# Moving a trailing-mean pool from VectorE to GpSimd, and respacing weight write-backs, in a streaming-encoder block

### Which function is being tuned?

```python
D_MODEL, SEQ, D_FF = 1024, 4096, 2816
POOL_WINDOWS = (2, 4, 8, 16)          # on 4 channel groups of 128

def multiscale_pool(p, w_pool, pool_scale):
    pg = p.reshape(B, S, POOL_GROUPS, POOL_GROUP_DIM).astype(jnp.float32)
    c0 = jnp.concatenate([zeros, jnp.cumsum(pg, axis=1)], axis=1)
    for g, w in enumerate(POOL_WINDOWS):
        cg = c0[:, :, g]
        lag = jnp.concatenate([zeros(w - 1), cg[:, :S + 1 - w]], axis=1)
        cnt = jnp.minimum(pos, float(w))[None, :, None]
        outs.append((cg[:, 1:] - lag) / cnt - pg[:, :, g])
    mixed = jnp.stack(outs, axis=2).astype(p.dtype)
    return einsum('bsgc,gcd->bsgd', mixed, w_pool).reshape(B, S, POOL_WIDTH) * pool_scale

def token_mixing(h, mem, ...):
    q, k, v, g_out, f_low, p_in, xq, gates = split(h @ w_in)
    y_a = (rms_norm(gla_chunked(q, k, v, log_a)) * silu(g_out)) @ w_up_gla
    y_b = multiscale_pool(p_in, w_pool, pool_scale) @ w_up_pool
    y_c = memory_cross_attention(xq, rms_norm(mem), w_mem_kv) @ w_up_xattn
    merged = sum of sigmoid(gates_i) * y_i
    return merged @ w_o
```

### Which lines change?

The pool's sums go from VectorE's program to GpSimd's. There they stand behind the issue of the load that takes the slot of the pool's slab, and ahead of the wait and issue of the next load. VectorE's last step for a group, one instruction that scales and subtracts, becomes two on GpSimd; a group takes its additions, a scaling and a subtraction. TensorE's map of a group waits for GpSimd's semaphore, and the first SiLU of the output gate, which overwrites the pool's input, waits for the last group. `kept_at` gives the index of the use at which a slab is written back, in uses of that slab: one per mixer for the mixer's weights. Before, the up projection of the memory branch and its gates were written at the second use, that of the linear attention and its gates at the third, and all else of the mixer at the first. Now these are the third and the fourth, the pool's up projection, its gates and four slabs of the projection (second half of v, k, both of the output gate) the second, and the rest the first.

```diff
         def kept_at(slab):
-            if slab[0] == "up_xattn" or slab[0] == "w_in" and slab[3] >= 4112 + 2048:
-                return 1
-            if slab[0] == "up_gla" or slab[0] == "w_in" and 4112 <= slab[3] < 4112 + 1024:
+            name, _, _, c0, _ = slab
+            if name in ("w1_in", "w2_in"):
+                return 1 if c0 % DFF < (12 if name == "w1_in" else 4) * 128 else 0
+            if name == "up_gla" or name == "w_in" and 4112 <= c0 < 5136:
+                return 3
+            if name == "up_xattn" or name == "w_in" and c0 >= 6160:
                 return 2
-            if slab[0] == "w1_in" and slab[3] % DFF < 12 * 128 or slab[0] == "w2_in" and slab[3] % DFF < 4 * 128:
+            if name == "up_pool" or name == "w_in" and (c0 >= 5136 or c0 in (1536, 512, 2048, 2560)):
                 return 1
             return 0
...
         def pool_program(pool):
+            def window(u, g):
+
+                pool.wait_ge(act_done, A["p", u, g])
+                n = 16 + U
+                src = pT_ext[:, g, :]
+                for s in range(g + 1):
+                    w = 1 << s
+                    dst = (plA, plB)[s % 2]
+                    if s:
+                        pool.wait_ge(pool_done, G["window", u, g, s - 1])
+                    elif g:
+                        pool.wait_ge(pool_done, G["mixed", u, g - 1])
+                    pool.tensor_tensor(out=dst[:, 2 * w - 1:n], in0=src[:, 2 * w - 1:n], in1=src[:, w - 1:n - w],
+                                       op=ALU.add).then_inc(pool_done, G.tick("window", u, g, s))
+                    src = dst
+                pool.wait_ge(pool_done, G["window", u, g, g])
+                mean = (plB, plA)[g % 2]
+                pool.tensor_scalar(out=mean[:, 16:n], in0=src[:, 16:n], scalar1=0.5 ** (g + 1), scalar2=None,
+                                   op0=ALU.mult).then_inc(pool_done, G.tick("mean", u, g))
+                pool.wait_ge(pool_done, G["mean", u, g])
+                pool.tensor_tensor(out=mixedT[:, g, :], in0=mean[:, 16:n], in1=pT_ext[:, g, 16:n],
+                                   op=ALU.subtract).then_inc(pool_done, G.tick("mixed", u, g))
...
+            units = [i for i, slab in enumerate(plan) if slab[0] == "w_in" and slab[3] == 3088]
             for i, slab in enumerate(plan):
...
                 pool.dma_start(out=dst, in_=src).then_inc(w_in_slot[i % NSLOT], 16)
+                if i - NSLOT in units:
+                    for g in range(4):
+                        window(units.index(i - NSLOT), g)
...
                 def pool_map(g, bank):
-                    pe.wait_ge(dve_done, V["mixed", u, g])
+                    pe.wait_ge(pool_done, G["mixed", u, g])
                     mm(bk[bank][:], wpool[:, g, :], mixedT[:, g, :], True, True).then_inc(pe_done, P.tick("pm", u, g))
...
                 def silu_g(c):
                     act.wait_ge(pe_done, P["g", u, c])
+                    if c == 0:
+                        act.wait_ge(pool_done, G["mixed", u, 3])
...
-                def pool(g):
-
-                    dve.wait_ge(act_done, A["p", u, g])
...
-                        dve.tensor_tensor(out=dst[:, 2 * w - 1:n], in0=src[:, 2 * w - 1:n], in1=src[:, w - 1:n - w],
-                                          op=ALU.add).then_inc(dve_done, V.tick("window", u, g, s))
...
-                    dve.scalar_tensor_tensor(out=mixedT[:, g, :], in0=src[:, 16:n], scalar=0.5 ** (g + 1),
-                                             in1=pT_ext[:, g, 16:n], op0=ALU.mult, op1=ALU.subtract).then_inc(
-                        dve_done, V.tick("mixed", u, g))
...
                 normed(0)
-                pool(0)
                 largest(1, 3, 6)
-                pool(1)
                 normed(1)
                 scan(0)
                 scan(1)
                 largest(2, 0, 1)
-                pool(2)
                 normed(2)
                 scan(2)
                 scan(3)
                 largest(3, 2, 3)
-                pool(3)
                 normed(3)
```

More of the change, by code:

```diff
@@ L222, in emit @@
         dve_done = sem("dve_done")
+        pool_done = sem("pool_done")
+        G = Tally()
         const_in = sem("const_in")
@@ L415, in pool_program @@
         def pool_program(pool):
+            def window(u, g):
[19 more added lines that the diff above has]
+                                   op=ALU.subtract).then_inc(pool_done, G.tick("mixed", u, g))
+                if u == 0:
+                    if g:
+                        pool.wait_ge(pool_done, G["head", g - 1])
+                    else:
+                        pool.wait_ge(const_in, consts)
+                    pool.tensor_tensor(out=headf[:], in0=src[:, 16:32], in1=invc[:, g, :], op=ALU.mult).then_inc(
+                        pool_done, G.tick("head part", g))
+                    pool.wait_ge(pool_done, G["head part", g])
+                    pool.tensor_tensor(out=mixedT[:, g, 0:16], in0=headf[:], in1=pT_ext[:, g, 16:32],
+                                       op=ALU.subtract).then_inc(pool_done, G.tick("head", g))
+                    G["mixed", u, g] = G.n
+            units = [i for i, slab in enumerate(plan) if slab[0] == "w_in" and slab[3] == 3088]
             for i, slab in enumerate(plan):
@@ L1528, in normed @@
                                       op=ALU.mult).then_inc(dve_done, V.tick("P", u, b))
-                def pool(g):
-                    dve.wait_ge(act_done, A["p", u, g])
[L1533 to L1541, removed]
-                        dve.tensor_tensor(out=dst[:, 2 * w - 1:n], in0=src[:, 2 * w - 1:n], in1=src[:, w - 1:n - w],
-                                          op=ALU.add).then_inc(dve_done, V.tick("window", u, g, s))
-                        src = dst
-                    dve.wait_ge(dve_done, V["window", u, g, g])
-                    dve.scalar_tensor_tensor(out=mixedT[:, g, :], in0=src[:, 16:n], scalar=0.5 ** (g + 1),
-                                             in1=pT_ext[:, g, 16:n], op0=ALU.mult, op1=ALU.subtract).then_inc(
-                        dve_done, V.tick("mixed", u, g))
[L1549 to L1559, removed]
                 def scan(hh):
```

### What does the profiler show before the change?

One profiled execution on the slowest core, in us unless ns is written; L12 is line 12 of the kernel. 1 busy time (PEld: TensorE's weight loads), 2 busy tenths in 40 slices (PEclk: granted clock), 3 DMA queues, 4 the chain that ended last, 5 costly groups with the idle time before them and its releaser, 6 DMA issues.

```text
span 3292.3 us, 46391 instructions; the slowest of 8 cores (3259.3 to 3292.3 us)
## 1 busy us (share of the span) xinstructions
PE 3149.9 (96%) x15744; PEld 1460.6 (44%) x15744; DVE 1386.8 (42%) x2042; ACT 1213.9 (37%) x2403; POOL 238.2 (7%) x384
## 2 busy tenths in 40 slices
PE   6999899999999999999999999999999998989998
PEld 2444444444444444444444444444444444444443
DVE  2216647421421575741242266664133227575313
ACT  4115536322411463631241245553133126363313
POOL 1101000000000000000000000000000000000000
PEclk9999999999999999999999999999999999999999
DMA  8899985977873646262353353434155153434323
GB/s 167 155 211 185 186 191 110 170 178 130 213 217 103 183 116 188 97 179 83 112 185 126 127 161 120 150 110 140 64 167 173 61 170 116 157 113 154 97 80 138
DMA packets 208693, 475.92 MB, mean 145 GB/s; under 512 B 61648, under 2 KB 151888, under 8 KB 174672
## 3 DMA queue, kind: packets, MB, share of 16 engines
q0 software_dynamic: 127168, 354.61, 42.4%
q1 hardware_dynamic: 30608, 105.76, 9.6%
q10 hardware_dynamic: 50688, 12.59, 2.3%
HBM read 465.74 MB, written 72.35 MB: 163 GB/s over the span
## 4 chain that ended last, share of the span: by engine, by line
PE 76%; DMA 6%; DVE 6%; ACT 5%; issue 5%; ACTq 0%; DVEq 0%; SPq 0%; POOL 0%; POOLq 0%
PE ps L446 76%; DMA wring<-w_up_gla 2%; DVE ybuf L1542 2%; DMA wring<-ffn_w_out 2%; ACT state L1274 2%; DMA wring<-ffn_w_in 1%; ACT state L992 1%; DVE nmax L1516 1%; DVE uT L1564 1%; DVE hbuf L1347 1%; DMA xres<-x 1%; DMA y<-xres 1%; DVE state L1641 1%; ACT hbuf L1316 1%; DVE uT L1504 1%
## 5 line engine op out<-in xcount | busy, mean ns | idle before, releaser
L446 PE MATMUL ps<-hT,wring 128*128 128x512 bf16 x8704 | 1952.7, 381 | 29.9 <-ACT uT L1151 12.0
L446 PEld LDWEIGHTS ps<-hT,wring 128*128 128x128 bf16 x8704 | 846.3, 98 | 1057.3 <-issue 74.9
L446 PE MATMUL ps<-wring,uT 128*128 128x512 bf16 x3328 | 722.7, 379 | 2.4 <-DMA wring<-ffn_w_out 2.3
L1440 DVE TENSOR_TENSOR uT<-satmp,ps 128x512 bf16<-128x512 f32 x352 | 241.4, 687 | 913.7 <-PE ps L446 872.4
L1031 ACT ACTIVATE satmp<-ps 128x512 f32<-128x512 f32 x352 | 209.9, 598 | 874.7 <-PE ps L446 874.5
L446 PEld LDWEIGHTS ps<-wring,uT 128*128 128x128 bf16 x3328 | 325.0, 98 | 393.9 <-issue 4.0
L430 POOL DMA_DIRECT2D wring<-wscr x294 | 163.5, 556 | 2305.8 <-PE ps L446 2130.8
L1358 DVE TENSOR_TENSOR ybuf<-ps,gbuf 128x512 f32<-128x512 f32 x192 | 132.4, 691 | 398.2 <-ACT state L985 395.0
L985 ACT ACTIVATE state<-ps 128x512 bf16<-128x512 f32 x192 | 114.9, 598 | 469.2 <-PE ps L446 458.0
L446 PE MATMUL ps<-uT,wring 128*128 128x512 bf16 x1024 | 257.1, 384 | 16.5 <-DMA wring<-w_up_gla 13.9
L1303 ACT ACTIVATE satmp<-ps 128x512 f32<-128x512 f32 x192 | 114.0, 598 | 392.6 <-DVE uT L1674 134.3
(11 more groups left out here) (118 smaller groups left out, 1597.6 us busy)
## 6 DMA issues: line engine op xcount, KB each, us to landing
wring<-wscr POOLq DMA_DIRECT2D x220, 1024.0 KB, 6.1
wscr<-wring SPq DMA_DIRECT2D x44, 1024.0 KB, 10.0
wring<-ffn_w_in POOLq DMA_DIRECT2D x24, 1024.0 KB, 17.5
wring<-wscr POOLq DMA_DIRECT2D x46, 512.0 KB, 5.4
wring<-wscr POOLq DMA_DIRECT2D x28, 768.0 KB, 5.5
wring<-w_in POOLq DMA_DIRECT2D x20, 1024.0 KB, 23.1
xres<-x SPq DMA_DIRECT2D x32, 512.0 KB, 7.9
y<-xres SPq DMA_DIRECT2D x32, 512.0 KB, 5.9
```

Source lines behind the costliest of these rows:

```text
L446: return pe.matmul(out, lhsT=lhsT, rhs=rhs, start=start, stop=stop)
L1440: dve.tensor_tensor(out=uT[:, j, h * U:(h + 1) * U], in0=satmp[:, i % 2, :], in1=psb[(base + 2 * (i % 3) + 1) % 8][:], op=ALU.mult).then_i ...
```

### How fast was the old version?

| | |
|---|---|
| time, median of 3 runs | 3293.65 us |
| time of the profiled execution | 3293.82 us |
| its span, slowest core | 3292.3 us |
| spans of the 8 cores | 3259.3 to 3292.3 us |
| PE, matmuls | 3149.9 us busy, 96% |
| DVE (VectorE) | 1386.8 us busy, 42% |
| ACT (ScalarE) | 1213.9 us busy, 37% |
| POOL (GpSimd) | 238.2 us busy, 7%, DMA issues alone |
| DMA | 475.92 MB moved, mean 145 GB/s |
| landing of `wring<-wscr`, 1 MB in bf16 | 6.1 us median |
| landing of `wring<-w_in`, the same slab from float32 | 23.1 us median |
| landing of `wscr<-wring`, write-back of 1 MB | 10.0 us median |

### What was predicted before the run?

TensorE was taken to bound the kernel, busy nearly throughout. From 3293.7 us, 10 us came off for VectorE's relief and nothing for the write-backs, giving about 3284 us, range 3258 to 3325.

### What happened to the run time?

The edit hardly moved the run time (-0.18%).

The changed kernel's ratio to the kernel before is 0.9982 (95% interval 0.9974 to 0.999): faster by 0.18%, some 6 of 3294 us. The raw medians of 22 runs each, 3323.12 us against 3297.78 us before, point the other way because both include runs in which the cores of one die had a lower granted clock; all ratios here leave such runs out, and the profile after is read from cores 0 to 3 (granted clock 0.993 to 0.994), since cores 4 to 7 were at 0.936 to 0.943 in it. The median span of cores 0 to 3 is 3269.2 us, against 3277.1 us before.

What follows compares the result with a forecast made beforehand.

Steps and rivals of the forecast that it cites:

- the write-backs' term: Branch stages of the first four mixers: TensorE's waits for branch weights change by 8 us less to 8 us more, counted nothing.
- What VectorE's relief is worth: Middle of each mixer: at most some 16 of the 78 us taken from VectorE lie on the path.
- What the move brings of it: Middle of each mixer: about 10 us expected back over the run from taking the pool's sums off VectorE.
- That the sums fit on GpSimd: Before each mixer's first pool map: 18 GpSimd instructions at 1.2 to 1.5 us each, just in time within about 30.5 us.
- The case of 2.5 us each: GpSimd's pool sums: 45 us a mixer, 14.5 over its 30.5; TensorE stalls 116 us in all, time about 3400 us.
- That loads held back would not hurt: GpSimd's loads behind the pool's sums: two or three weight loads held back, used only after the state updates begin.

### Why the prediction had about the right total for the wrong reasons

The forecast was 10 us saved of 3294, 3284 us, in a range of 3258 to 3325; measured was a ratio of 0.9982 (0.9974 to 0.999), about 6 us saved. That the two are close is luck: the 6 us did not come from where the forecast had its 10. The main cause of the saving is the respacing of the write-backs, which the prediction had put at nothing: with it alone, and the pool left on VectorE, the kernel took 0.997 (0.9956 to 0.9985) of the time before. The pool's move, which was to bring all 10 us, brought nothing that can be measured by itself: 0.9993 (0.9979 to 1.0007). Two steps failed: GpSimd's work was taken as free for VectorE, and the write-backs' term was set to nothing. Two parts of a mixer are named below: the stretch from its first matmul to the first map of the pool, and the branch stage, from the sums of squares of the attention's output nearly to the last branch gate; their times are means over cores.

- **The write-backs.** The prediction said that stores leaving the first mixer and float32 loads entering the next three would balance. They don't quite. In the first mixer's branch stage the mean busy share of the DMA engines was 1.10 (in the 80 us that hold it on one core) and TensorE stood waiting for weights. With the write-backs respaced the share there was 0.97, and the stage fell from 72.6 us to 63.3, the length that it has in mixers which wait for no load. The later mixers took in the 14.7 MB more that the changed kernel reads from HBM (480.42 against 465.74 MB) at a smaller price: the second mixer's stage rose by 3.2 us, the third's fell by 1.5, and the fourth's rose by 2.3, with the write-backs respaced alone. The sum is 5.4 us of branch stages saved; the measured ratio would give 10, within an interval of 5 to 15 us. The term was mis-sized because TensorE's 13.9 us of waits (for the attention's up projection alone) were read as the waits for all branch weights and as a sum over the kernel, when more than half of them (7.5 us) stood in the one stage that the change empties. Such waits also show too little: with those for the other weights they came to 11.4 us in that core's first mixer, whose branch stage, 80.0 us, was 16.7 us longer than 63.3. Over half of the rest is TensorE's clock: behind waits of 2.94 and 4.52 us in that stage the granted clock was 0.5 (1.2 GHz, the lower of two levels), and eight matmuls took 3.29 and 3.57 us where 1.89 is usual, 3.1 us more in all.
- **What VectorE's relief is worth.** The prediction said that at most some 16 us of VectorE's 78 lie on the path. That was close. With the sums left out on both engines, the stretches to the pool's map, added up over the eight mixers, fell from 482.4 to 463.0 us, 19.4 us, and the kernel took 0.9961 (0.9946 to 0.9977) of the time, 13 us less (the first mixer's branch stage gave 2.5 us back).
- **What the move brings of it.** The prediction counted 10 us as received, because it took GpSimd's work as free as long as TensorE doesn't wait for it. This step failed by its mechanism. With the pool on GpSimd alone, those stretches summed to 478.9 and 475.7 us in two profiles: 12.7 to 15.9 of the 19.4 us were given back. GpSimd's instructions and VectorE's two-operand steps on SBUF held each other up: VectorE's scan of the forget gates took 1.54 to 1.78 us on average instead of 1.21, the scaling of the softmax 1.35 to 1.36 instead of 1.23. Behind them stand the maxima, the exponentials and the evacuations that TensorE waits for: as means over the 8 cores, its waits for the general evacuations rose from 13.7 to 19.0 and 18.1 us (10.5 without the pool), while those for the transposed probabilities fell from 12.2 only to 9.0 and 6.9 (2.9 without the pool). The plainest sight of it is the kernel in which GpSimd had just four subtractions a mixer: run in one piece of 4.03 us, they stretched a scaling from 1.23 to 3.87 us, and the kernel was slower than before (1.0032, interval 1.0019 to 1.0045), though VectorE did no pool work.
- **That the sums fit on GpSimd.** Right. 18 instructions took 25.5 us in a mixer where 30.5 us were to be had, on average 1.4 us each as forecast, and the last group was ready 1.35 us ahead of TensorE's first map. The case of 2.5 us each and a time near 3400 us did not come. TensorE waited for GpSimd once, for 2.0 us, in the first mixer.
- **That loads held back would not hurt.** Borne out by the second mixer's branch stage, which is 69.5 us with the write-backs respaced alone, where no load is held back, and 70.1 with both parts; with the pool on GpSimd alone it is 66.7 and 64.4 us, against 66.3 before. The first mixer's stage, 72.6 us before, is 76.6 and 75.5 us with the pool on GpSimd alone, but also 75.1 without any pool, so the loads held back aren't needed to explain it; TensorE gets there earlier and, it seems, waits for the same loads.

The Trainium skill, "SBUF — State Buffer", section "Who interferes with whom", has a rule that bears on the failed step: a VectorE instruction with two SBUF inputs contends with a GpSimd instruction that reads SBUF, and whichever starts second waits in full; one with at most one SBUF input (outside some fast modes) does not. These traces agree in that scans and scalings, which read two SBUF operands, grew as said (scans from 1.21 to between 1.54 and 1.79 us), while the maxima, which read PSUM, stayed at 677 ns before and 674 after. They show two things besides: beside four GpSimd instructions in one run a scaling waited until the whole run was over (2.64 us longer), not for one instruction, and a copy of 64 columns with one SBUF input grew too (from 0.19 to 0.94 us on average on one core); whether it ran in a fast mode no run here shows.

Open: both parts together (0.9982) are no faster than the write-backs alone (0.997). The intervals overlap, so whether the pool's move costs something in their company isn't settled; the median spans in the profiles, 3271.5 and 3270.0 us of the two dies with the write-backs alone and 3269.2 us of one die with both, show no cost.

### What carries over to other kernels?

Work taken from a busy engine and given to an idle one is free only if the two don't hold each other up: look at which instructions of the first engine will run while the second one works, and count their lengthening into the sum. Here a run of four GpSimd instructions with no wait between them, beside the softmax scaling, cost more (a ratio of 1.0032) than 18 with waits between (0.9993); whether its unbroken length or its place did that wasn't tested. For transfers, don't balance megabytes over the kernel: find the one stage where the DMA engines are busy throughout and the compute engine stands, and move whatever can wait out of it into stages with room.

### What did the runs show of the hardware that was not expected?

- On GpSimd the multiplication by a constant, with one input, was slower than the addition of two: at the median 1.49 us for 128x512 in float32, against 1.06 us for an addition of up to 128x527. VectorE's addition of the same shape takes 0.70 us.
- A copy of 64 columns in float32 on VectorE, 0.19 us before, averaged 0.94 us on one core of the changed kernel and 0.34 on another: small instructions are held up as well, by what happens to run on GpSimd at that moment. Copies that began just ahead of a GpSimd instruction took 0.18 us; on the first of these cores, those that began inside one took 1.04 to 1.26 us and ended within 0.06 us of its end. How much a mixer loses so depends on how the two programs fall against each other; the stretch to the pool's map was 59.0 us at best, often 60.5, and 63.6 to 63.9 in a few mixers with the same program.
